# Three projections of a recurrence as products of split parts, with their inputs laid out anew

### What is the reference?

```python
xx = token_shift(x) - x
xm = x[None] + xx[None] * mix[:, None, None, :]        # six mixtures
r, k, v = jnp.einsum('nbsd,nde->nbse', xm[:3], w_rkv)  # three 1024x1024 projections, float32
xv, xw, xa, xg = xm[2], xm[3], xm[4], xm[5]
w_log = -jax.nn.softplus(-(w0 + jnp.tanh(xw @ w1) @ w2)) - 0.5
decay = jnp.exp(-jnp.exp(w_log))
a = jax.nn.sigmoid(a0 + (xa @ a1) @ a2)
g = jax.nn.sigmoid(xg @ g1) @ g2
kk = heads(k * k_k); kk = kk / jnp.maximum(jnp.sqrt(jnp.sum(kk * kk, -1, keepdims=True)), 1e-12)
k = k * (1 + (a - 1) * k_a)
_, y = lax.scan(_wkv7_step, state0, xs)                # the recurrence over r, decay, k, v, kk, a
```

### What was edited?

The mixtures and weights of the three projections are split into a high part (a ScalarE copy to the fp32r type) and a low part (a GpSimd subtraction), and a product is three fp32r passes by the existing helper `product3`, in place of one float32 product. Unit tiles other than v, bonus and gate get a single buffer, the masks `start` shrink to one chunk, and the high and raw weights of even units lie where the scan's first slots are, so these slots are loaded only when TensorE has done with unit 6. The decay and a low-rank products are interleaved slice by slice, and the loops over units are unrolled.

```diff
+        def laid_out(sb, low_parts):
+
+            sb("ri_shim_given", [P, 32])
+            raw1 = sb("ri_raw1", [P, 3, KD, P], low_parts)
+            wh1 = sb("ri_wh1", [P, 3, KD, P], F32R)
+            rows = [sb(name, shape) for name, shape in (("ri_t1", [P, T]), ("ri_t2", [P, T]), ("ri_ones", [P, P]))]
+            sb("ri_shim_ones", [P, 144])
+            rows += [sb("ri_w0", [P, 2, KD]), sb("ri_cols", [P, 3, KD])]
+            sb("ri_shim_cols", [P, 72])
+            xh = sb("ri_xh", [P, 3, KD, T], F32R)
+            xw = sb("ri_xw", [P, 3, KD, T], low_parts)
+            raw0v = sb("ri_raw0v", [P, KD, P], low_parts)
+            rows += [sb(name, shape) for name, shape in (
+                ("ri_mid", [P, 3, T]), ("ri_wu", [P, 2, 3, P]), ("ri_start", [P, 2, RC]), ("ri_work", [P, 17, T]))]
+            sb("ri_hold_carried", [P, 3456])
+            wh0 = sb("ri_wh0", [P, 3, KD, P], F32R)
+            raw0 = sb("ri_raw0", [P, 2, KD, P], low_parts)
+            return (raw0, raw0v, raw1), xw, (wh0, wh1), xh, rows
...
+        r, k_, dec, a = (work[:, n, :] for n in range(4))
+        v = work[:, 4:6]
+        arbk = work[:, 6:10]
+        kk, kn, b, c, cp, rc, nrm = (work[:, n, :] for n in range(10, 17))
...
+        def copies(n, what):
+
+            return n * len(ORDER) + AT[what] + 1
+
+        def splits(n, what):
+
+            return n * len(SPLIT) + NTH[what] + 1
+
+        def parts(n, count):
+
+            return 1 + 5 * n + count
...
+                def store_arbk(n, done):
+                    sp.wait_ge(parts_done, parts(n, 4))
+                    sp.dma_start(d["arbk"][n], arbk).then_inc(done, 16)
+
+                def store(n):
+                    u = n % 2
                     sp.wait_ge(out_ready, n + 1)
-                    sp.dma_start(d["arbk"][bass.ds(n, 1)].rearrange("o p c t -> p (o c) t"), arbk[:, u]).then_inc(stored[u], 16)
                     sp.dma_start(rows(d["bonus"], n), bonus[:, u]).then_inc(stored[u], 16)
-                    sp.dma_start(rows(d["vg"][0], n), a5[:, u, 2]).then_inc(stored[u], 16)
+                    sp.dma_start(rows(d["vg"][0], n), v[:, u]).then_inc(stored[u], 16)
                     sp.dma_start(rows(d["vg"][1], n), gate[:, u]).then_inc(stored[u], 16)
 
-                load(0, 0)
-                load(0, 1)
+                load(0)
                 sp.dma_start(w0[:], d["w0a0_cols"]).then_inc(small_loaded, 16)
                 sp.dma_start(cols[:], d["k_cols"]).then_inc(small_loaded, 16)
-                sp.dma_start(start[:], d["starts"]).then_inc(small_loaded, 16)
+                sp.dma_start(start[:], d["starts"][:, :, 0:RC]).then_inc(small_loaded, 16)
                 sp.dma_start(norm[:], d["lnx_cols"]).then_inc(small_loaded, 16)
-                sp.dma_start(ones[:], d["ones64"]).then_inc(small_loaded, 16)
-                with sp.Fori(0, KD // 2 - 1) as i:
-                    for u in range(2):
-                        store(i, u)
-                        load(i + 1, u)
+                sp.wait_ge(mixed, 6 * KD)
+                sp.wait_ge(low_done, 4)
+                sp.dma_start(ones[:], d["ones64"]).then_inc(ones_loaded, 16)
+                load(1)
+                for n in range(KD - 2):
+                    sp.wait_ge(bank_done, copies(n, 5))
+                    load(n + 2)
+                    store_arbk(n, arbk_stored)
+                    store(n)
                 for to, name in zip(masks, ("mask2", "lmask", "emask", "eye2", "ident", "mean64", "centre64")):
                     sp.dma_start(to[:], d[name]).then_inc(masks_loaded, 16)
                 src = d["arbk"].rearrange("q p c t -> p q c t")
+                sp.wait_ge(bank_done, copies(KD - 2, 5))
+                sp.wait_ge(arbk_stored, 16 * 2)
...
+                for k in range(KD):
+                    for j, n in enumerate((3, 4)):
+                        col, rank, slot = LOW[n]
+                        pe.wait_ge(mixed, 2 * k + j + 1)
+                        mm = pe.matmul(two[ROWS[slot], j, :], low[:, k, col:col + rank], early[j][:, k, :], start=(k == 0),
+                                       stop=(k == KD - 1))
+                        if k == KD - 1:
+                            mm.then_inc(low_done, 1)
+                for s, (col, rank, bank) in enumerate(LATE):
+                    pe.wait_ge(low_ready, s + 1)
+                    for k in range(KD):
+                        pe.wait_ge(mixed, 2 * KD + k + 1)
+                        mm = pe.matmul(two[0:rank, bank, :], low[:, k, col:col + rank], early[0][:, k, :], start=(k == 0),
+                                       stop=(k == KD - 1))
+                    mm.then_inc(low_done, 1)
...
-                            pe.wait_ge(copied, i * 12 + (6 * u + j + 1))
-                            if what < 3:
-                                for k in range(KD):
-                                    if what == 0 and k == KD // 2:
-                                        pe.wait_ge(squared, n + 1)
-                                        pe.wait_ge(rooted, n + 1)
-                                        pe.matmul(two[:, 0, :], ones[:], sq, start=True, stop=True).then_inc(summed, 1)
-                                    mm = pe.matmul(acc[:, j, :], wt[:, u, what, k, :], xm[:, what, k, :], start=(k == 0),
-                                                   stop=(k == KD - 1))
...
+                    pe.wait_ge(w_loaded[u], 16 * LOADS * (n // 2 + 1))
+                    for j, what in enumerate(ORDER):
+                        if n:
+                            pe.wait_ge(copied, copies(n - 1, what))
+                        if what < 3:
+                            pe.wait_ge(w_hi, splits(n, what))
+                            pe.wait_ge(w_lo, splits(n, what))
+                            for k in range(KD):
+                                if n == 0:
+                                    pe.wait_ge(x_hi, NTH[what] * KD + k + 1)
+                                    pe.wait_ge(x_lo, NTH[what] * KD + k + 1)
+                                if what == 0 and k == KD // 2:
+                                    if n == 0:
+                                        pe.wait_ge(ones_loaded, 16)
+                                    else:
+                                        pe.wait_ge(rooted, n)
+                                    pe.wait_ge(squared, n + 1)
+                                    pe.matmul(two[:, 0, :], ones[:], sq[:], start=True, stop=True).then_inc(summed, 1)
+                                mm = product3(pe, acc[:, j, :], (wh[u][:, what, k, :], wl(u, what)[:, k, :]),
+                                              (xh[:, what, k, :], xlow[:, what, k, :]), k == 0, k == KD - 1)
+                        elif what == 5:
+                            pe.matmul(acc[:, j, :], wu[:, u, 1, :], mid[:, 1, :], start=True, stop=False)
+                            mm = pe.matmul(acc[:, j, :], wu[0:32, u, 2, :], mid[0:32, 2, :], start=False, stop=True)
+                        else:
+                            rank = ROWS[LOW[what][2]]
+                            mm = pe.matmul(acc[:, j, :], wu[rank, u, 0, :], mid[rank, 0, :], start=True, stop=True)
+                        mm.then_inc(bank_done, 1)
+                    pe.wait_ge(rk_done, n + 1)
+                    pe.matmul(two[:, 1, :], ones[:], t1[:], start=True, stop=True).then_inc(rk_summed, 1)
...
+                def split_w(n, what):
+                    act.wait_ge(w_loaded[n % 2], 16 * LOADS * (n // 2 + 1))
+                    act.activation(wh[n % 2][:, what], raw(n % 2, what), ACT.Copy).then_inc(w_hi, 1)
+
+                def low_out(slot):
+                    rows = ROWS[slot]
                     act.wait_ge(low_done, slot + 1)
-                    act.activation(mid[0:rank, slot, :], two[0:rank, bank, :], low_funcs[slot]).then_inc(low_ready, 1)
...
+                    act.activation(mid[rows, max(slot - 1, 0), :], two[rows, slot % 2, :], low_funcs[slot]).then_inc(low_ready, 1)
+
+                for what in SPLIT:
+                    split_w(0, what)
+                low_out(0)
+                low_out(1)
+                for s, what in enumerate(SPLIT):
+                    for k in range(KD):
+                        act.wait_ge(mixed, (3 + s) * KD + k + 1)
+                        act.activation(xh[:, what, k], xw[:, what, k], ACT.Copy).then_inc(x_hi, 1)
+                    if s < 2:
+                        low_out(2 + s)
...
+                        if what in SPLIT and n + 1 < KD:
+                            split_w(n + 1, what)
...
+                dve.wait_ge(low_done, 1)
+                for k in range(KD):
+                    mixture(early[0], 5, k)
+                dve.wait_ge(rows_stored, 16 * TT)
+                dve.wait_ge(low_done, 2)
+                for what in SPLIT:
                     for k in range(KD):
+                        mixture(xw[:, what], what, k)
...
+                    if n:
```

(233 more changed lines are left out.)

88 lines of the change are left out of this document (10 added, 78 removed).

### What does the profiler show before the change?

The page is one execution under the profiler, slowest core; times in us unless marked ns, Lnnn a source line. Parts: engine busy times, 40 slices in busy tenths (PEclk is TensorE's granted clock), DMA queues, the critical chain, the costliest instruction groups (busy, mean ns, idle before and its releaser), DMA issues. The chain is left out here.

```text
span 3671.6 us, 58619 instructions
## 1 busy us (share of the span) xinstructions
PE 3484.7 (95%) x22263; PEld 2857.7 (78%) x22263; DVE 2290.2 (62%) x3624; ACT 1478.4 (40%) x2438; POOL 1334.5 (36%) x821
## 2 busy tenths in 40 slices
PE   7999989899988999899999899999999998899998
PEld 5787866788988999888888544798888874678887
DVE  5713168425999887788888766545576335756642
ACT  4212246334545997333333233323255313435540
POOL 3724400434777334544222011331244521423452
PEclk9999989999999999999999999999999999999999
DMA  8634410645668889999999535212333341033331
GB/s 301 213 98 125 157 49 1 228 140 172 215 220 278 318 318 338 364 370 363 358 355 350 167 115 152 77 55 84 110 98 101 116 145 70 1 104 93 100 118 58
DMA packets 367109, 651.16 MB, mean 177 GB/s; under 512 B 23944, under 2 KB 227592, under 8 KB 363716
## 3 DMA queue, kind: packets, MB, share of 16 engines
q1 hardware_dynamic: 321468, 475.37, 39.3%
q0 software_dynamic: 36864, 134.23, 9.8%
q10 hardware_dynamic: 8584, 38.89, 2.7%
HBM read 557.64 MB, written 96.00 MB: 178 GB/s over the span
## 5 line engine op out<-in xcount | busy, mean ns | idle before, releaser
L100 PE MATMUL ex_hb<-wb_x_hi,ex_uh 128*128 128x384 f32 x1024 | 350.2, 342 | 16.9 <-POOL ex_ul L1705 10.7
L101 PE MATMUL ex_hb<-wb_x_lo,ex_uh 128*128 128x384 f32 x1024 | 344.2, 336 | 0.0
L102 PE MATMUL ex_hb<-wb_x_hi,ex_ul 128*128 128x384 f32 x1024 | 344.1, 336 | 0.0
L100 PE MATMUL es_ob<-es_vh,es_ah 128*128 128x512 f32 x768 | 300.1, 391 | 11.7 <-DVE es_al L2077 11.7
L101 PE MATMUL es_ob<-es_vl,es_ah 128*128 128x512 f32 x768 | 299.7, 390 | 0.0
L102 PE MATMUL es_ob<-es_vh,es_al 128*128 128x512 f32 x768 | 299.5, 390 | 0.0
L100 PE MATMUL pf_acc<-wb_x_hi,pf_wh 128*128 128x512 f32 (+2 forms) x768 | 289.0, 376 | 5.0 <-POOL pf_wl L2460 4.4
L2056 POOL DMA_INDIRECT es_near<-in_peer_v,wb_picked x128 | 173.4, 1355 | 330.7 <-DVE wb_po L2080 325.3
L102 PE MATMUL pf_acc<-wb_x_hi,pf_wl 128*128 128x512 f32 (+2 forms) x768 | 288.7, 376 | 0.0
L101 PE MATMUL pf_acc<-wb_x_lo,pf_wh 128*128 128x512 f32 (+2 forms) x768 | 288.5, 376 | 0.0
L743 POOL TENSOR_TENSOR ip_wl<-ip_raw,ip_wh 128x512 fp32r<-128x512 f32 x128 | 189.3, 1487 | 220.1 <-ACT ip_wh L666 219.9
(11 more groups left out here) (542 smaller groups left out, 8871.6 us busy)
## 6 DMA issues: line engine op xcount, KB each, us to landing
ex_u<-in_uT SPq DMA_DIRECT2D x128, 512.0 KB, 4.8
es_v<-in_peer_v SPq DMA_DIRECT2D x31, 2048.0 KB, 17.3
ip_raw<-in_w_in SPq DMA_DIRECT2D x112, 256.0 KB, 4.1
scratch_act<-ex_ge SPq DMA_DIRECT2D x128, 192.0 KB, 5.0
scratch_G<-eg_gates ACTq DMA_DIRECT2D x12, 2048.0 KB, 9.3
es_ge<-scratch_act SPq DMA_DIRECT2D x31, 768.0 KB, 6.4
es_g<-scratch_G SPq DMA_DIRECT2D x31, 768.0 KB, 10.2
fo_raw<-in_w_up SPq DMA_DIRECT2D x44, 512.0 KB, 5.0
```

Of the source, the lines that this page charges most:

```text
L100: pe.matmul(out, left[0], right[0], start=start, stop=False)
L101: pe.matmul(out, left[0], right[1], start=False, stop=False)
L102: return pe.matmul(out, left[1], right[0], start=False, stop=stop)
```

### How fast was the old version?

| | before |
|---|---|
| median of 3 runs | 3677.81 us |
| profiled execution, its own time | 3673.6 us |
| its span in the profile | 3671.6 us |
| TensorE matmul busy | 3484.7 us (95%) |
| VectorE busy | 2290.2 us (62%) |
| ScalarE busy | 1478.4 us (40%) |
| GpSimd busy | 1334.5 us (36%) |
| mean granted TensorE clock | 0.976 |
| first unit's first product | 2107.05 us |
| last unit's last product begins | 2318.24 us |
| scan's first product | 2321.73 us |

### What was expected?

It took the units as bound by TensorE before and by VectorE's chain after the change; 24 us off units 1 to 7 and 0 to 3 us off unit 0 gave 3677.8 - 26 = 3652 us, range 3643 to 3664.

### Faster or slower?

The kernel now needs 0.91% more time.

The changed kernel takes 3712.28 us (median of 4 runs, 3711.97 to 3713.37) against 3677.69 us: 1.0091 times the time before, 95% interval 1.0079 to 1.0104. It is slower by 34.6 us.

What follows compares the result with a forecast made beforehand.

Steps and rivals of the forecast that it cites:

- a product of three split passes: Each of a unit's 24 projection products: 0.69 us from start to start, taking TensorE's unit down 4.1 us to 22.4 us.
- VectorE's chain of 22 us: In each unit: VectorE's chain ends 21.98 us after the unit's start, is not shortened, and the last product waits for it.
- a unit would take 23.1 us: Units 1 to 7: 21.98 us of VectorE's chain plus 1.06 us to the next unit; 3.4 us off each, 24 us.
- GpSimd's work ahead of the first unit: Before and during the first unit: GpSimd splits 24 slices of 512 columns, some 32 us, and TensorE follows it.
- GpSimd's work of a unit: In each unit: three weight subtractions of 1024 columns, about 2.67 us each, 8 us, fit in 23 us.
- The term for the first unit: Unit 0: the shorter mixing order starts the unit earlier, so 0 to 3 us better.
- The other side: Single buffer's store queues behind the weight load, units 27 us, first slices 10 us more: 3691 us; slower had chance 0.04.

### Why was the prediction wrong?

**The main cause.** GpSimd's new subtractions and VectorE's operations stop each other, and VectorE's chain sets the length of a unit. In the changed kernel a VectorE product of two tensors took 2.77 us beside a GpSimd subtraction of 2.42 us, against 0.69 us before; in one unit three operations lost 5.8 us so. Over units 1 to 7 VectorE was busy for 156.6 us, and for 122.6 with every GpSimd subtraction cut to 32 columns. So cut (without the low parts, but with all passes) the kernel took 3649.23 us, 0.9912 times the time before; with the weights' subtractions of units 1 to 7 moved to VectorE, nothing left out, it took 3681.5 us, 1.0002 times before, against 1.0091 for the change.

**What was right.** The prediction said that a product of three split passes takes 0.69 us (in the changed kernel 0.68 to 0.70 from start to start at full granted clock), that VectorE's chain of 22 us, and no longer TensorE, would then end a unit, and that a unit would take 23.1 us. With the subtractions cut short the units took 23.1 us on average, and the changed kernel's own last unit, which has none beside it, 23.7. The predicted 3652 us is close to the 3649 us of that run, but in part by luck: that run also leaves out GpSimd's work ahead of the first unit, which the prediction had priced, and there it was 5.7 us better than before where 0 to 3 were forecast.

**The step that failed.** The prediction forecast 3652 us and 3712.28 were measured. It summed GpSimd's work of a unit, about 8 us of subtractions, found that it fits into 23 us, and counted it as free. It fits, but it was not charged to VectorE, which it stops. The chain of 21.98 us was taken over as if VectorE were alone, and units 1 to 7, forecast at 23.1 us, took 28.8 on average (201.8 us in all, 161.9 with short subtractions). Of this difference of 39.9 us, VectorE's longer busy time makes up some 34. With 24 products more in each of TensorE's waits 13.3 us came back (the kernel took 3701.24 us): in the longer wait its granted clock had fallen (0.84 in such a unit, 1.00 with the extra products), and the unit that followed began at the lower level (0.50). So a part of the loss is the delay's effect on the clock, not the delay itself. How large a part is open: with the extra products VectorE's busy time fell too, by 3.8 us, and with short subtractions the clock was not full in every unit either (0.93 to 1.00).

The Trainium skill states the rule in "SBUF — State Buffer", section "Who interferes with whom": a VectorE instruction with two SBUF inputs contends with a GpSimd instruction that reads SBUF, a `tensor_scalar` in a 2-port mode does too, and the one that comes second blocks fully. The trace agrees in what came out, though it does not show an operation's mode: 0.69 us became 2.77 and 0.42 became 2.61, each ending 0.3 to 0.6 us after GpSimd's own end, while a reciprocal of one tensor with a whole subtraction beside it kept its 3.35 us.

**The term for the first unit was mis-sized.** The prediction put the stretch to the end of the first unit at 0 to 3 us better; it became 17.9 us longer (84.0 against 66.1 us), and 60.4 us with short subtractions. The prediction priced GpSimd's 24 subtractions of mixtures, which TensorE follows, at some 32 us; they took 49.9 from the first start to the last end. In the trace, three VectorE operations beside the first weights' subtractions lost 2.1 us each, and GpSimd's first subtraction of a mixture took 15.62 us instead of its shortest 1.27, while VectorE's 24 mixtures ran without a gap; 20.6 us together. This fits where the 23.6 us between 84.0 and 60.4 fall: 7.0 ahead of the first unit's first product and 16.6 behind it. No run separates the two, so this split is read from the trace and not shown by an experiment.

**The other side was named wrongly.** The prediction saw a slower kernel only if the store of the single buffer stretched the units to 27 us and the splitting ahead of the first unit cost 10 us more. With the new layout and unsplit float32 products the units took 25.7 us and the kernel 0.9962 times the time before, and with the same layout and short subtractions the units took 23.1: buffers, late loads and unrolled loops did not stretch them.

### What carries over to other kernels?

Work given to GpSimd is free only if VectorE, in the same stretch, runs operations that do not compete with it: look at which operations of the critical chain read two SBUF tensors or are a plain `tensor_scalar` or copy (a copy of 0.36 us took 2.52 beside a subtraction in unit 1), and price each that starts second at its own time plus what is left of GpSimd's operation. When a change takes the bottleneck from one engine, the next chain must be priced with the change's own side effects on it, not from the trace before. And a longer wait of TensorE can cost more than its length: here the granted clock was 0.50 after waits of 6 us.

### What did the runs show of the hardware that was not expected?

A run of 24 VectorE operations without a semaphore wait between them kept GpSimd out for the whole run, not for one operation: a subtraction whose shortest time is 1.27 us lasted 15.62. This is no general rule: beside the first weights' subtractions, GpSimd got in between two VectorE operations with no wait between them (those at 2080.43 and 2083.20), and the second was held up for 2.82 us. What decides between the two outcomes no run shows.

The change also moves one of the two low-rank factors to other partitions. The products of a and decay, 64 rows each, took 1.98 us for four passes before, when both used the same half of the rows. With one on the first 64 partitions and the other on the last 64, in the kernel with the layout alone (TensorE's timeline):

```profile
...
2127.62 1.13 PE L2770 MATMUL ri_acc<-ri_mid,ri_wu 64*128 64x512 f32 x4
...
```

four passes take 1.13 us, 0.85 us less in each unit, which is the difference between units of 26.5 and 25.7 us. So the two products run beside each other, at least in part.
